# Where the probability tiles of an attention head are normalised: two of four per head moved to GpSimd

## The chip, the cores and the metric

The kernel runs on one core of one Trainium2 chip. The metric is the device time of one launch in microseconds (us). The median of three timed runs is compared; one further execution was taken with the hardware profiler, and all rows shown here come from that one.

The engines are named as in the profile: PE is TensorE (its matmuls; PEld is its weight loads), DVE is VectorE, ACT is ScalarE, POOL is GpSimd and SP is SyncE.

## The reference

One encoder layer for two independent groups of 512 tokens with 1024 features, in float32. The change touches one part of it only, the latent attention with 8 heads:

```
s = q_nope . k_nope + q_rope . k_rope        # per head, 512 x 512
p = softmax(s * scale, axis=-1)
o = p @ v                                    # v: 512 x 64 per head
```

Around it stand an input projection and a Fourier mix ahead of the heads, then the output projection, a cross-attention into 256 memory tokens, a SwiGLU and a final RMSNorm.

## The kernel before

Every engine has a program of its own; semaphores alone set the order between them. A matrix product is made of three matmuls on a rounded part (`hi`) and a remainder (`lo`) of each operand: ScalarE copies the `hi` out of PSUM or out of the loaded tile, VectorE or GpSimd subtracts it from the whole to give the `lo`.

The two token groups run one after the other (`for g in range(G)`). In each the 8 heads run as a software pipeline of slots; heads 1 to 4 stand in a hardware loop (`Fori`, two slots to a turn), the others are written out. The 512 x 512 probabilities of a head are four tiles of 128 queries x 512 keys, `prob[:, slot, t, :]` with t = 0 to 3, in one of two slots. In the slot of head h the engines do this, each in its own order:

- PE (`head_slot`): `head_probs` transposes the normalised tiles of head h into PSUM, block b = 0 and 1, each made of pieces of all four tiles (L1805); then the query and key transposes of head h+2 (L1787); the second half of the scores of head h+1; the transposes of blocks 2 and 3; the first half of the scores of head h+2; and `head_values`, eight matmuls (L1815, L1816).
- ACT: `y_low` of head h-1, the `hi` copies `pt_hi` of blocks 0 and 1, `act_hi` (the output of head h-1), `qt_hi` and `kt_hi` of head h+2, the exponentials of tiles 0 and 1 of head h+1, `pt_hi` of blocks 2 and 3, the exponentials of tiles 2 and 3, then its `head_normalise` (tile 1 of head h+1), then `v_st`. All copies go through one helper, line 776.
- DVE: `y_sum` of head h-1 (L1244), the first row maximum of head h+1 (L1221), `pt_lo` of blocks 0 and 1 (L1174), `qt_lo` and `kt_lo` of head h+2, the second maximum, `pt_lo` of blocks 2 and 3, then its `head_normalise` of head h+1: for each half a reciprocal of two row sums (L1229) that counts up `inverted`, and multiplications in place by it (L1233).
- POOL: staging copies of queries and keys for head h+4 or later (L667, L668), the remainder `act_lo` of the output of head h-1, the remainder of `v_st` of head h+1 (both L622).

Block 0 of `head_probs` waits until all four tiles are normalised: in the kernel before on `prob_ready`, three per head from DVE (tiles 0, 2, 3), and `prob_second`, one per head from ACT (tile 1).

Of the kernel before, what the change touches and what calls it, by code (L numbers as in the profile page):

```python
# [27 lines left out]
ALU = mybir.AluOpType  # L28
ACT = mybir.ActivationFunctionType
# [3 lines left out]
P = 128  # L33
# [40 lines left out]
def build(nc, x, mem, tables, ln_pair, w_in, q_norm_g, w_uq, kv_norm_g, w_ukv, w_fnet, w_out, ln_x_g,  # L74
          mem_norm_g, w_xq, w_xkv, w_xo, w_gate_up, w_down, final_norm_g, y):
    G, S, D = x.shape
# [6 lines left out]
    HEADS = 8  # L83
# [7 lines left out]
    T = S // P  # L91
# [66 lines left out]
    with ctx:  # L158
# [3 lines left out]
        def at(name, kb, shape, dt=F32):  # L162
            return nc.alloc_sbuf_tensor_at(name, shape, dt, offset=nc_base + int(kb * K))

        def sem(name):
            return ctx.enter_context(nc.semaphore(name))
# [51 lines left out]
        prob = at("prob", R + 44, [P, 2, T, S])  # L218
# [56 lines left out]
        rowinv = stats[:, 56:64]  # L275
# [47 lines left out]
        negated = Count(sem("negated"), 2 * HEADS)  # L323
        exps = Count(sem("exps"), T * HEADS, T)
        inverted = Count(sem("inverted"), 2 * HEADS)
        prob_ready = Count(sem("prob_ready"), (T - 1) * HEADS)
        prob_second = Count(sem("prob_second"), HEADS)
        t_full = Count(sem("t_full"), 5 * HEADS, 10)
        pt_hi_done = Count(sem("pt_hi_done"), T * HEADS)
        t_free = Count(sem("t_free"), 5 * HEADS, 2)  # L330
# [72 lines left out]
        scale = float(DQ) ** -0.5  # L403
# [213 lines left out]
        def _(pool):  # L617
# [3 lines left out]
            def sub(out, whole, hi):  # L621
                return nc.gpsimd.tensor_tensor(out, whole, hi.bitcast(F32), ALU.subtract)  # L622
# [7 lines left out]
            def weights_lo(g, name, start=0, stop=None):  # L630

                nk = next(p[1] for m, _, p in order if m == name)
                for w in range(W[name] + start, W[name] + (nk if stop is None else stop)):
                    weight_lo(g, w + RING)
# [8 lines left out]
            def odd_lo(g, c):  # L643
                pool.wait_ge(fodd_hi.sem, fodd_hi.at(g, c + 1))
                sub(f_lo[:, c, 2:4].rearrange("p k r c -> p (k r) c"), f_odd[:, c % 2],
                    f_hi[:, c, 2:4].rearrange("p k r c -> p (k r) c")).then_inc(f_ready.sem, 1)
# [14 lines left out]
            def stage(g, h):  # L661

                if not isinstance(h, int) or h > 0:
                    pool.wait_ge(qk_full.sem, qk_full.at(g, 2 * h))
                if isinstance(h, int):
                    nc.gpsimd.tensor_tensor(stats[:, 26:27], eps, eps, ALU.mult)
                nc.gpsimd.tensor_copy(q_st[:], q_tok[:, :, ds(h * DQ, DQ)]).then_inc(staged.sem, 1)  # L667
                nc.gpsimd.tensor_copy(k_st[:, :, 0:NOPE], kv_tok[:, :, ds(h * DKV, NOPE)]).then_inc(staged.sem, 1)  # L668

            def value_lo(g, h, slot):  # L670
                pool.wait_ge(vs_hi.sem, vs_hi.at(g, h + 1))
                sub(v_st[:, slot, :, DV:2 * DV], kv_tok[:, :, ds(h * DKV + NOPE, DV)],
                    v_st[:, slot, :, 0:DV]).then_inc(vs_ready.sem, 1)

            def head_out(g, h, pair, j, staging):

                pool.wait_ge(y_hi_done.sem, y_hi_done.at(g, h + 1))
                o = slice(DV * j, DV * j + DV)

                if staging:  # L680
                    pool.wait_ge(staged.sem, staged.at(g, 2 * (h + 4) + 2))
                else:
                    pool.wait_ge(vs_ready.sem, vs_ready.at(g, min(h + 2, HEADS)))
                sub(act_lo[o, pair, :], y_sum[o, :], act_hi[o, pair, :]).then_inc(y_ready.sem, 1)
                pool.wait_ge(y_ready.sem, y_ready.at(g, h + 1))

            for g in range(G):
                weights_lo(g, "u")
                for i in range(2):
                    weights_lo(g, f"z{i}", 0, 4)  # L690
                    odd_lo(g, 2 * i)
                    weights_lo(g, f"z{i}", 4, 6)
                    odd_lo(g, 2 * i + 1)
                    weights_lo(g, f"z{i}", 6, 8)
                rotate_key(g)
                weights_lo(g, "q0")
                weights_lo(g, "kv0")

                pool.wait_ge(psum_free.sem, psum_free.at(g, TEN["kv0"] + T))
                stage(g, 0)  # L700
                weights_lo(g, "kv1")
                value_lo(g, 0, 0)
                weights_lo(g, "q1")
                stage(g, 1)
                stage(g, 2)

                pool.wait_ge(qrot.sem, qrot.at(g, 12))
                stage(g, 3)
                value_lo(g, 1, 1)
                with pool.Fori(0, LOOPED) as i:  # L710
                    for j in range(2):
                        h = i * 2 + j + 1
                        stage(g, h + 3)
                        head_out(g, h - 1, i, j, True)
                        value_lo(g, h + 1, j)
                for h in range(1 + 2 * LOOPED, HEADS):
                    head_out(g, h - 1, (h - 1) // 2, (h - 1) % 2, False)
                    if h + 1 < HEADS:
                        value_lo(g, h + 1, (h + 1) % 2)
                head_out(g, HEADS - 1, PAIRS - 1, 1, False)  # L720
                for name in ("out0", "out1", "xk0", "xk1", "xv0", "xv1", "xq0", "xq1", "xo0", "xo1"):
                    weights_lo(g, name)
# [36 lines left out]
            for w in range(NW2):  # L759
                down_lo(w)  # L760
                i, c = divmod(w - 3, CHUNKS)
                if i == 5 and 2 <= c < 2 + T:
                    t = c - 2
# [10 lines left out]
        def _(act):  # L774
# [63 lines left out]
                                         bias=negmax[:, slot * T + t:slot * T + t + 1], scale=scale,  # L838
                                         accum_out=rowsum[:, slot * T + t:slot * T + t + 1]).then_inc(exps.sem, 1)

            def head_normalise(g, h, slot):

                c = slot * T + 1
                act.wait_ge(inverted.sem, inverted.at(g, 2 * h + 1))
                nc.scalar.activation(prob[:, slot, 1, :], prob[:, slot, 1, :], ACT.Copy,
                                     scale=rowinv[:, c:c + 1]).then_inc(prob_second.sem, 1)

            def head_prob_t(g, h, slot, b):
                act.wait_ge(t_full.sem, t_full.at(g, 5 * h + b + 1))
                copy(pt_hi[:, b, :], ps[:, TV_BANK + (5 * slot + b) % 2, :]).then_inc(pt_hi_done.sem, 1)  # L850
# [11 lines left out]
            def head_slot(g, h, slot, pair, first=False, scores=True, qk=True):  # L862

                if not first:
                    head_low(g, h - 1, 1 - slot)
                head_prob_t(g, h, slot, 0)
                head_prob_t(g, h, slot, 1)
                if not first:
                    head_out(g, h - 1, pair, 1 - slot)
                if qk:  # L870
                    head_qk(g, h + 2, slot)
                if scores:
                    head_exp(g, h + 1, 1 - slot, (0, 1))
                head_prob_t(g, h, slot, 2)
                head_prob_t(g, h, slot, 3)
                if scores:
                    head_exp(g, h + 1, 1 - slot, (2, 3))
                    head_normalise(g, h + 1, 1 - slot)
                    head_value(g, h + 1, 1 - slot)


# [14 lines left out]
            for g in range(G):  # L896
# [44 lines left out]
                weights_hi(g, "q1", CK, CQ)  # L941
                head_qk(g, 1, 1)
                head_exp(g, 0, 0)
                head_normalise(g, 0, 0)
                head_slot(g, 0, 0, 0, first=True)
                with act.Fori(0, LOOPED) as i:
                    for j in range(2):
# [194 lines left out]
            for w in range(NW2):  # L1142
                i, c = divmod(w, CHUNKS)
# [7 lines left out]
                if i == 5 and 4 <= c < 4 + T:  # L1151
                    t = c - 4
# [14 lines left out]
        def _(dve):  # L1167
# [57 lines left out]
            def head_normalise(g, h, slot):  # L1225
                for half in range(2):
                    o = slice(slot * T + 2 * half, slot * T + 2 * half + 2)
                    dve.wait_ge(exps.sem, exps.at(g, T * h + 2 * half + 2))
                    nc.vector.reciprocal(rowinv[:, o], rowsum[:, o]).then_inc(inverted.sem, 1)  # L1229
                    dve.wait_ge(inverted.sem, inverted.at(g, 2 * h + half + 1))  # L1230
                    for t in ((0,), (2, 3))[half]:
                        c = slot * T + t
                        nc.vector.tensor_scalar(prob[:, slot, t, :], prob[:, slot, t, :], rowinv[:, c:c + 1], None,  # L1233
                                                ALU.mult).then_inc(prob_ready.sem, 1)

            def head_prob_t(g, h, slot, half):
                for b in range(2 * half, 2 * half + 2):
# [425 lines left out]
            for w in range(NW2):  # L1663
                i, c = divmod(w, CHUNKS)
# [29 lines left out]
        def _(pe):  # L1694
# [102 lines left out]
                          True, True).then_inc(s_full.sem, 1)  # L1797

            def head_probs(g, h, slot, half):
                pe.wait_ge(prob_ready.sem, prob_ready.at(g, (T - 1) * (h + 1)))  # L1800
                pe.wait_ge(prob_second.sem, prob_second.at(g, h + 1))
                for b in range(2 * half, 2 * half + 2):
                    pe.wait_ge(t_free.sem, t_free.at(g, 5 * h + b - 1))
                    for t in range(T):
                        last = nc.tensor.transpose(ps[:, TV_BANK + (5 * slot + b) % 2, t * P:(t + 1) * P],  # L1805
                                                   prob[:, slot, t, b * P:(b + 1) * P], ident[:])
                    last.then_inc(t_full.sem, 1)
# [328 lines left out]
```

## Time and profile before

| | before |
|---|---|
| median of 3 runs (lowest to highest) | 1535.35 us (1534.1 to 1535.95) |
| time of the profiled execution | 1536.23 us |
| its span, first to last instruction | 1534.4 us |
| mean granted clock of TensorE | 0.974 |
| busy: PE, PEld | 1415.9 us (92%), 1182.3 us (77%) |
| busy: DVE, ACT, POOL | 868.3 us (57%), 670.4 us (44%), 720.5 us (47%) |

The span is the time between the first and the last instruction; the device time is a little longer. The busy shares are means over stages that differ much; the heads of the first group lie between about 130 and 214 us of the span, those of the second group between about 526 and 610 us. In rows of the timeline the first number is the start and the second the duration in us; `x8` merges eight instructions, and a bracket gives the idle time of the engine before the row and what ended it.

### The profile page before, as it was taken

What the parts mean: (1) busy time and instruction counts of PE and PEld (TensorE: products, weight loads), DVE (VectorE), ACT (ScalarE), POOL (GpSimd) and SP (SyncE); (2) the same over time, 40 slices, a digit from 0 to 9 for tenths busy, and PEclk for the clock granted to TensorE, in tenths of its full rate; (3) what the DMA queues carried; (4) which work ended last, traced back from release to release, by engine and by line L of the source; (5) the groups of instructions that cost most, each with busy time, mean ns of one, the idle gap of its engine ahead of it and who ended that gap; (6) DMA issues with size and microseconds to landing.
All of it is one profiled execution on the core that took longest, in us unless ns stands there. A gap on an engine that the chain in (4) does not pass through costs nothing. (4 is left out here: it accounts for less than half of the span.)

```text
span 1534.4 us, 19163 instructions
## 1 busy us (share of the span) xinstructions
PE 1415.9 (92%) x6928; PEld 1182.3 (77%) x6928; DVE 868.3 (57%) x1190; ACT 670.4 (44%) x1291; POOL 720.5 (47%) x584
## 2 busy tenths in 40 slices
PE   6998899999999988999998699999999997999767
PEld 4987678887889766888787488888888885886556
DVE  2557843224444695330636876666666654567886
ACT  4346855535325486553535423333333332434333
POOL 3443236841444432595145845555555542444452
PEclk9999999999999999999998899999999998999979
DMA  7311024522322200454152133233333337853213
GB/s 250 84 53 42 0 90 125 178 63 69 96 56 72 69 1 21 145 172 117 56 161 86 55 104 103 103 104 103 103 105 106 106 103 240 302 157 85 73 55 137
DMA packets 95641, 159.15 MB, mean 104 GB/s; under 512 B 8128, under 2 KB 40768, under 8 KB 95552
## 3 DMA queue, kind: packets, MB, share of 16 engines
q1 hardware_dynamic: 94976, 155.88, 31.7%
q10 hardware_dynamic: 576, 2.10, 0.4%
q8 instruction: 54, 0.88, 0.2%
q14 instruction: 35, 0.29, 0.1%
HBM read 129.37 MB, written 28.57 MB: 103 GB/s over the span
## 5 line engine op out<-in xcount | busy, mean ns | idle before, releaser
L622 POOL TENSOR_TENSOR w_lo<-w_raw,w_hi 128x512 fp32r<-128x512 f32 (+2 forms) x234 | 302.8, 1309 | 285.4 <-ACT w_hi L776 284.2
L776 ACT ACTIVATE w_hi<-w_raw 128x512 fp32r<-128x512 f32 (+2 forms) x234 | 139.1, 604 | 267.8 <-PE ps L1703 259.6
L1701 PE MATMUL ps<-h_hi_P,w_hi 128*128 128x512 f32 x616 | 241.9, 393 | 14.7 <-DVE gate L1556 10.8
L1702 PE MATMUL ps<-h_lo_P,w_hi 128*128 128x512 f32 x616 | 240.8, 391 | 0.0
L1703 PE MATMUL ps<-h_hi_P,w_lo 128*128 128x512 f32 x616 | 240.7, 391 | 0.0
L622 POOL TENSOR_TENSOR w_lo<-w_sum,w_hi 128x512 fp32r<-128x512 f32 x88 | 117.4, 1337 | 123.8 <-ACT w_hi L776 123.8
L622 POOL TENSOR_TENSOR w_lo<-a_raw,w_hi 128x512 fp32r<-128x512 f32 x77 | 102.3, 1329 | 149.9 <-ACT w_hi L776 149.9
L1701 PE MATMUL ps<-w_hi 128*128 128x512 f32 x308 | 126.3, 410 | 35.4 <-DVE w_lo L1174 24.3
L1701 PEld LDWEIGHTS ps<-h_hi_P,w_hi 128*128 128x128 f32 x616 | 116.4, 189 | 40.9 <-POOL w_lo L622 11.2
L1701 PE MATMUL ps<-w_hi,act_hi 128*128 128x512 f32 (+1 forms) x384 | 140.8, 367 | 1.6 <-issue 1.6
L1703 PE MATMUL ps<-w_hi,act_lo 128*128 128x512 f32 (+1 forms) x384 | 140.1, 365 | 0.0
L1702 PE MATMUL ps<-w_lo,act_hi 128*128 128x512 f32 (+1 forms) x384 | 140.1, 365 | 0.0
L1703 PEld LDWEIGHTS ps<-h_hi_P,w_lo 128*128 128x128 f32 x616 | 116.3, 189 | 24.5
L1702 PEld LDWEIGHTS ps<-h_lo_P,w_hi 128*128 128x128 f32 x616 | 116.5, 189 | 23.9
L1174 DVE TENSOR_TENSOR w_lo<-wd,w_hi 128x512 fp32r<-128x512 f32 x77 | 82.0, 1066 | 84.3 <-ACT w_hi L776 72.6
L1703 PE MATMUL ps<-w_hi,w_lo 128*128 128x512 f32 x308 | 123.2, 400 | 0.0
L1702 PE MATMUL ps<-w_lo,w_hi 128*128 128x512 f32 x308 | 123.1, 400 | 0.0
L622 POOL TENSOR_TENSOR w_lo<-gu_raw,w_hi 128x512 fp32r<-128x512 f32 x60 | 89.7, 1495 | 66.1 <-ACT w_hi L776 65.0
L776 ACT ACTIVATE w_hi<-w_sum 128x512 fp32r<-128x512 f32 x88 | 54.8, 626 | 123.0 <-PE ps L1703 79.3
L1701 PEld LDWEIGHTS ps<-w_hi 128*128 128x128 f32 x308 | 60.0, 195 | 59.5 <-issue 39.7
L776 ACT ACTIVATE w_hi<-wd 128x512 fp32r<-128x512 f32 x77 | 48.0, 623 | 84.9 <-DVE wd L1603 31.4
L776 ACT ACTIVATE w_hi<-a_raw 128x512 fp32r<-128x512 f32 x77 | 48.2, 626 | 82.0 <-PE ps L1703 66.8
(227 smaller groups left out, 3137.1 us busy)
## 6 DMA issues: line engine op xcount, KB each, us to landing
gu_raw<-in_w_gate_up SPq DMA_DIRECT2D x22, 1024.0 KB, 5.5
a_raw<-a_mem SPq DMA_DIRECT2D x77, 256.0 KB, 2.8
w_raw<-in_w_xkv SPq DMA_DIRECT2D x64, 256.0 KB, 3.0
a_mem<-down_sum SPq DMA_DIRECT2D x44, 256.0 KB, 2.6
wd<-in_w_down SPq DMA_DIRECT2D x44, 256.0 KB, 3.8
a_mem<-act_t SPq DMA_DIRECT2D x33, 256.0 KB, 2.1
w_raw<-in_w_out SPq DMA_DIRECT2D x32, 256.0 KB, 2.7
w_raw<-in_w_xq SPq DMA_DIRECT2D x32, 256.0 KB, 2.9
```

Source lines behind the costliest of these rows:

```text
L622: return nc.gpsimd.tensor_tensor(out, whole, hi.bitcast(F32), ALU.subtract)
L776: return nc.scalar.activation(out, in_, ACT.Copy)
L1174: return nc.vector.tensor_tensor(out, whole, hi.bitcast(F32), ALU.subtract)
L1701: nc.tensor.matmul(out, s_hi, m_hi, start=start, stop=False, skip_group_check=more)
L1702: nc.tensor.matmul(out, s_hi, m_lo, start=False, stop=False, skip_group_check=more)
L1703: return nc.tensor.matmul(out, s_lo, m_hi, start=False, stop=stop, skip_group_check=more)
```

## The change

Tile 0 and tile 2 stay with VectorE. Tile 3, which VectorE did, and tile 1, which ScalarE did, go to GpSimd, where each is a tensor-tensor multiplication in place by a broadcast column of `rowinv`. GpSimd does tile 1 behind the first reciprocal of a head and tile 3 behind the second. In its program the pair of the next head stands behind `head_out` and ahead of `value_lo`; the pairs of heads 0 and 1 stand around `stage(g, 3)`. The two semaphores are renamed, with two counts per head each, and TensorE waits for both.

```diff
-        prob_ready = Count(sem("prob_ready"), (T - 1) * HEADS)
-        prob_second = Count(sem("prob_second"), HEADS)
+        prob_even = Count(sem("prob_even"), 2 * HEADS)
+        prob_odd = Count(sem("prob_odd"), 2 * HEADS)
...
+            def head_normalise(g, h, slot):
+                for half in range(2):
+                    t = 2 * half + 1
+                    c = slot * T + t
+                    pool.wait_ge(inverted.sem, inverted.at(g, 2 * h + half + 1))
+                    nc.gpsimd.tensor_tensor(prob[:, slot, t, :], prob[:, slot, t, :],
+                                            rowinv[:, c:c + 1].broadcast_to([P, S]), ALU.mult).then_inc(prob_odd.sem, 1)
...
                 pool.wait_ge(qrot.sem, qrot.at(g, 12))
+                head_normalise(g, 0, 0)
                 stage(g, 3)
+                head_normalise(g, 1, 1)
                 value_lo(g, 1, 1)
...
                         head_out(g, h - 1, i, j, True)
+                        head_normalise(g, h + 1, j)
                         value_lo(g, h + 1, j)
...
                     if h + 1 < HEADS:
+                        head_normalise(g, h + 1, (h + 1) % 2)
                         value_lo(g, h + 1, (h + 1) % 2)
...
-            def head_normalise(g, h, slot):
-
-                c = slot * T + 1
-                act.wait_ge(inverted.sem, inverted.at(g, 2 * h + 1))
-                nc.scalar.activation(prob[:, slot, 1, :], prob[:, slot, 1, :], ACT.Copy,
-                                     scale=rowinv[:, c:c + 1]).then_inc(prob_second.sem, 1)
...
-                    for t in ((0,), (2, 3))[half]:
-                        c = slot * T + t
-                        nc.vector.tensor_scalar(prob[:, slot, t, :], prob[:, slot, t, :], rowinv[:, c:c + 1], None,
-                                                ALU.mult).then_inc(prob_ready.sem, 1)
+                    t = 2 * half
+                    c = slot * T + t
+                    nc.vector.tensor_scalar(prob[:, slot, t, :], prob[:, slot, t, :], rowinv[:, c:c + 1], None,
+                                            ALU.mult).then_inc(prob_even.sem, 1)
...
-                pe.wait_ge(prob_ready.sem, prob_ready.at(g, (T - 1) * (h + 1)))
-                pe.wait_ge(prob_second.sem, prob_second.at(g, h + 1))
+                pe.wait_ge(prob_even.sem, prob_even.at(g, 2 * (h + 1)))
+                pe.wait_ge(prob_odd.sem, prob_odd.at(g, 2 * (h + 1)))
```

## Rows read from the trace of the kernel before

**Rows 1.** Busy time of each engine in three stretches of the first group.

```profile
core 0: us, PE busy (x) PEld busy (x) DVE busy (x) ACT busy (x) POOL busy (x), PEclk, DMA share, GB/s
130.00:139.00 9.00, 7.04 (x25) 5.80 (x26) 8.03 (x18) 6.50 (x14) 0.32 (x2) 0.62 0.00 0
139.00:200.00 61.00, 53.09 (x282) 39.83 (x281) 54.92 (x106) 52.66 (x120) 17.04 (x23) 1.00 0.00 1
214.00:260.00 46.00, 45.21 (x248) 39.33 (x249) 16.09 (x18) 21.96 (x41) 27.47 (x20) 1.00 0.48 144
```

**Rows 2.** Timeline, end of the slot of head 1 and slot of head 2.

```profile
151.88 0.16 DVE L1229 RECIPROCAL stats<-stats 128x2 f32<-128x2 f32 x1
...
152.67 0.88 DVE L1233 TENSOR_SCALAR prob<-prob,stats 128x512 f32<-128x512 f32 x2
...
153.57 0.59 ACT L776 ACTIVATE y_low<-ps 64x512 f32<-64x512 f32 x1 [0.42 <-PE ps L1816]
...
153.69 0.65 PE L1805 MATMUL ps<-ident,prob 128*128 128x128 f32 x4 [0.16 <-DVE prob L1233]
154.19 0.68 DVE L1244 TENSOR_TENSOR y_sum<-ps,y_low 64x512 f32<-64x512 f32 x1 [0.64 <-ACT y_low L776]
...
154.93 0.66 PE L1805 MATMUL ps<-ident,prob 128*128 128x128 f32 x4 [0.60 <-DVE y_sum L1244]
...
155.62 0.60 ACT L776 ACTIVATE pt_hi<-ps 128x512 fp32r<-128x512 f32 x1 [0.65 <-PE ps L1805]
...
156.25 0.63 ACT L776 ACTIVATE act_hi<-y_sum 64x512 f32 x1
...
156.90 0.60 ACT L776 ACTIVATE qt_hi<-ps 96x512 fp32r<-96x512 f32 x1
...
157.53 0.69 DVE L1174 TENSOR_TENSOR qt_lo<-ps,qt_hi 96x512 fp32r<-96x512 f32 x1
...
161.28 0.15 DVE L1229 RECIPROCAL stats<-stats 128x2 f32<-128x2 f32 x1
```

**Rows 3.** Timeline, probabilities of head 7 in the first group.

```profile
198.15 0.88 DVE L1233 TENSOR_SCALAR prob<-prob,stats 128x512 f32<-128x512 f32 x2
...
201.62 1.03 PE L1805 MATMUL ps<-ident,prob 128*128 128x128 f32 x8
```

**Rows 4.** Instructions that write the tile prob, duration in ns (min/median/max).

```profile
L1233 DVE TENSOR_SCALAR prob<-prob,stats x48: 479/486/490, 133.2 to 594.6; 128x512 f32<-128x512 f32 x48
L845 ACT ACTIVATE prob<-prob,stats x16: 717/725/752, 133.6 to 593.9; 128x512 f32<-128x512 f32 x16
```

**Rows 5.** POOL's instructions by shape over the span: busy us, mean ns, idle before.

```profile
L622 POOL TENSOR_TENSOR v_st<-kv_tok,v_st 128x256 fp32r<-128x256 f32 x16 | 12.1, 759 | 54.4 <-ACT v_st L776 54.4
...
L622 POOL TENSOR_TENSOR act_lo<-y_sum,act_hi 64x512 f32 x8 | 10.2, 1271 | 2.1 <-POOL k_st L668 2.1
L766 POOL TENSOR_TENSOR x_res<-x_res,u_t 128x512 f32<-128x512 f32 x4 | 7.5, 1873 | 0.0
...
L667 POOL COPY q_st<-q_tok 128x384 f32<-128x384 f32 x8 | 4.0, 504 | 0.0
```

**Rows 6.** Timeline, a POOL instruction beside VectorE's multiplications, and one behind them.

```profile
143.37 0.88 DVE L1233 TENSOR_SCALAR prob<-prob,stats 128x512 f32<-128x512 f32 x2
143.47 0.41 ACT L776 ACTIVATE v_st<-kv_tok 128x256 fp32r<-128x256 f32 x1
...
143.96 0.87 POOL L622 TENSOR_TENSOR v_st<-kv_tok,v_st 128x256 fp32r<-128x256 f32 x1 [4.30 <-ACT v_st L776]
...
153.42 0.73 POOL L622 TENSOR_TENSOR v_st<-kv_tok,v_st 128x256 fp32r<-128x256 f32 x1 [3.60 <-ACT v_st L776]
```

**Rows 7.** Timeline, start of the slot of head 0, first group.

```profile
133.00 0.17 DVE L1229 RECIPROCAL stats<-stats 128x2 f32<-128x2 f32 x1
...
133.92 0.88 DVE L1233 TENSOR_SCALAR prob<-prob,stats 128x512 f32<-128x512 f32 x2
...
134.86 1.97 PE L1805 MATMUL ps<-ident,prob 128*128 128x128 f32 x8
```

More of the change, by code:

```diff
@@ L877, in head_slot @@
                     head_exp(g, h + 1, 1 - slot, (2, 3))
-                    head_normalise(g, h + 1, 1 - slot)
                     head_value(g, h + 1, 1 - slot)
@@ L943, in _ @@
                 head_exp(g, 0, 0)
-                head_normalise(g, 0, 0)
                 head_slot(g, 0, 0, 0, first=True)
```

## The prediction

> **What bounds the kernel now.** I read the page first. PE is busy for most of the span, so what counts is whether the change moves PE's work in the heads. The busy times by stretch [rows 1] say where PE has room. From 139 to 200 us, the slots of the heads, PE is busy 53.1 of 61 us, DVE 54.9 and ACT 52.7: no engine is full, so a ring of waits sets the pace. From 214 us, behind the heads, PE is busy 45.2 of 46 us: whatever the heads lose is lost for good. POOL works 17 of 61 us in the heads; it is free, but free is not the same as fast.
>
> Next I took the timeline of one slot and asked of each row what it waited for [rows 2]. The ring before: `y_sum` starts at 154.19; DVE then works without a gap (first maximum, `pt_lo`, `qt_lo` at 157.53 and on; no row of it carries an idle time) until the reciprocal at 161.28; PE's value matmuls and ACT's `y_low` run beside the end of that and release the next `y_sum`. The normalisation (from the reciprocal at 151.88 to 152.67 + 0.88 = 153.55) lies outside that ring, in the time in which DVE would wait for `y_low` anyway: DVE sits idle 0.64 us before `y_sum`. But it has an end of its own. PE starts block 0 at 153.69, 0.14 us behind the last multiplication, and block 1 at 154.93, released by `y_sum`. Behind block 1 ACT goes in order: `pt_hi` 155.62, `act_hi` 156.25, `qt_hi` 156.90, which ends at 157.50, and DVE's `qt_lo` starts at 157.53. So block 1 has no room at all, and block 0 has as much as PE's pause in front of block 1: four transposes need about 0.5 us of PE (eight take 1.03 in [rows 3]), so block 0 may start at 154.93 - 0.50 = 154.43 instead of 153.69 before anything moves: 0.74 us of room.
>
> **The change, part by part.**
>
> *Removed from ACT:* one activation of 0.725 us per head [rows 4]. It stands behind the last exponentials; behind it stand `v_st`, then `y_low`, and `y_low` waits for PE's value matmuls, 0.42 us at 153.57 [rows 2]. So the 0.725 us go into that wait: nothing. If ACT were late there, it would be worth up to 0.7 us a slot (a rival below).
>
> *Removed from DVE:* the third multiplication, 0.49 us alone [rows 4] and about 0.4 us in a row of two (0.88 - 0.49, [rows 2]). DVE then idles longer before `y_sum`, which waits for `y_low`: nothing.
>
> *Added to POOL:* two multiplications of 128x512 per head, of which the trace has no example with a broadcast operand. Upper neighbours: a two-input operation over 512 columns takes 1.27 us, one over 256 columns 0.76 on the mean; a slow case, two inputs beside other work, takes 1.87. Lower neighbour: a copy, one input, takes 0.50 for 384 columns, so by columns about 0.66 for 512 [rows 5]. I take 1.27 each: the instruction names two operands and differs from the subtraction only in its operator and in the column being repeated. That is 2.54 us alone.
>
> *Contention:* tile 1 will run on POOL while DVE multiplies tiles 0 and 2. The nearest row is POOL's `v_st` remainder: 0.87 us where its first 0.29 us lay beside DVE's multiplication (143.96 to 143.37 + 0.88 = 144.25), 0.73 us where it hardly touched one [rows 6]. So 0.14 us for one tail of a multiplication; for two whole ones I take 0.28 us. The bounds: nothing, and POOL standing still for both multiplications, 2 x 0.486 us [rows 4], less what of the first is over when POOL starts: 0.95 us. In the Trainium skill, "GPSIMD Engine Reference", section 1 (Specifications), says GpSimd's SBUF interfaces are shared with VectorE and contend with it when VectorE runs in a two-port mode; "VectorE: DVE Perf Modes" (perf-mode tier table) puts a float32 tensor_scalar in SBUF in such a mode. The trace agrees in direction with its 0.14 us; read as a full stop, the rule gives the heavy rival below, read as the row does, the forecast.
>
> So the pair takes P = 2 x 1.27 + 0.28 = 2.82 us from the first reciprocal on (range 2.54 to 3.49; 1.32 if the copy is the price). The second reciprocal comes right ahead of the multiplications at 152.67, before tile 1 is done on POOL, so it delays nothing.
>
> *Where it lands, slots of heads 1 to 5.* First reciprocal done 151.88 + 0.16 = 152.04; POOL starts 0.08 us later (it started 143.96 - 143.88 behind its releaser in [rows 6]); pair done 152.12 + 2.82 = 154.94; PE block 0 at 155.08 (the same 0.14 us) instead of 153.69. The room is 0.74, so block 1 starts at 155.08 + 0.50 = 155.58 instead of 154.93: **+0.65 us**. `pt_hi`, `act_hi`, `qt_hi`, `qt_lo` move with it, and behind `qt_lo` DVE has no gap until the next first reciprocal, which starts POOL's next pair. The ring now runs through POOL, and each slot is 0.65 us longer: P - 2.17. `pt_lo`, which DVE does before it, gives no cover: `qt_lo` is late whatever `pt_lo` does. At P = 2.54 it is +0.37, at 3.49 +1.32.
>
> *Slot of head 6.* There is no `qt_hi` any more; `act_hi` is followed by the exponentials of head 7 and by `pt_hi` of blocks 2 and 3, for which DVE's `pt_lo` waits in the same way. I count it like the five.
>
> *Slot of head 0.* Nothing covers it: PE waits for the tiles [rows 7], 133.92 + 0.88 = 134.80, and starts at 134.86. With the change: 133.00 + 0.17 + 0.08 + 2.82 + 0.06 = 136.13, **+1.27** (+0.99 at P = 2.54, +1.94 at 3.49).
>
> *Head 7.* PE first does a step of the output projection; it takes the tiles at 201.62, while they were ready at 199.03 [rows 3]. Ready 1.4 us later is still early: 0. Without that step it would cost the 1.4 us.
>
> *POOL's other work.* Behind the pair stands `value_lo` of the same head (0.73 us), needed only by the value matmuls at the end of the next slot; then the staging copies, which wait for PE's transposes of the next slot, and `act_lo`. No DMA issue stands in POOL's program, and none is moved on SP's. So nothing waits for POOL but PE.
>
> *Sum.* Per group 1.27 + 6 x 0.65 = 5.17 us, two groups 10.3 us. The profiled execution took 1536.23 us, 0.9 above the median: 1536.2 + 10.3 = 1546.5, against the median **1545.7 us**.
>
> **Rivals.**
>
> *Heavy contention.* POOL stands still during DVE's multiplications, or the broadcast multiplication costs what the 1.87 us row shows (P near 3.5 either way): (1.94 + 6 x 1.32) x 2 = 19.7 us, 1555 us. For it: a POOL row of 1.87 exists [rows 5]. Against: the 0.87 row, where the overlap cost half of itself. The clock adds to this side: in the stretch of head 0 TensorE was granted 0.62 on the mean, that is three quarters of it at the lower of its levels (1.2 of 2.4 GHz), and from 139 us on the upper one [rows 1]; a wait of 1.3 us more there may keep it low longer, 1 us per group if eight more transposes run at 1.97 instead of 1.03 us [rows 3, 7].
>
> *Hidden.* The repeated column is read like a scalar and a tile costs 0.66 us: P is 1.32, or about 1.6 with contention, below 2.17; the slots don't move, and head 0 starts within 0.1 us of before: 1535.3 us. The switch lies at P = 2.17, 1.09 us a tile. For it: the copy row. Against: two operands are named, and every two-input row of 512 columns in [rows 5] has 1.27 or more. The Trainium skill, "GPSIMD Engine Reference", section 4.1 (Engine selection), calls one-input work roughly line-rate and two-input work about twice as slow as VectorE, because of the shared read port; whether a repeated column counts as an input, neither it nor a row says.
>
> *Faster.* If `y_low` were late because of ACT, its 0.725 us would come off seven slots of each group: 10 us, 1525 us. It decides if `y_low` starts when ACT is free, and if POOL's pair is under 2.17. Against: `y_sum` waits for `y_low`, and `y_low` for PE, 0.42 us after ACT was done [rows 2].
>
> **How the numbers follow.** Forecast 0.60, its own range 1541.5 (P = 2.54: 6.4 us) to 1550; heavy 0.15; hidden 0.18; faster 0.07. The measurement tells 0.2% (3 us) from no change: slower 0.75, same 0.18, faster 0.07. The range from 1534.5 to 1552 takes in the forecast's own and most of hidden; it leaves out faster (0.07), a rest of hidden (0.03) and two thirds of heavy (0.10).
>
> **What would show it.** Two POOL multiplications per head, 1.3 to 1.6 us each, the first longer than the second; PE's block 0 released by POOL instead of DVE; block 1 directly behind block 0 and no longer released by `y_sum`; DVE with a gap of about 0.6 us before `qt_lo`, and 1 us or more before `y_sum`; first reciprocals 10.05 us apart instead of 161.28 - 151.88 = 9.40; everything behind the heads as before, shifted. I am wrong if the POOL tile takes under 1.09 us, if block 1 still waits for `y_sum`, or if the time lost in the heads comes back behind them.

## The result, and the profile after

The changed kernel takes 1550.32 us in the median (1549.0 to 1551.14) beside 1534.82 us for the kernel before (the three runs of the table above and a fourth): a ratio of 1.0100, 95% interval 1.0082 to 1.0117, or 15.5 us more. The forecast was 1545.7 us, 10.3 us more, with a range to 1552; 1550.32 lies just above the forecast's own part of that range, which ended at 1550. The sign held, and so did the forecast that the tiles come later than the slots have room for. The size was short by 5 us, and the way in which the time is lost on the engines is not the one that was forecast.

Busy time by engine on the page of the changed kernel (us, share of the span, instructions):

```profile
PE 1418.9 (92%) x6928; PEld 1182.6 (76%) x6928; DVE 879.6 (57%) x1174; ACT 660.1 (43%) x1275; POOL 757.0 (49%) x616
```

VectorE lost 16 instructions and yet is busy 11 us longer than before. The instructions that write the tile `prob`, changed kernel, duration in ns (min/median/max), say why; they answer to [rows 4]:

```profile
L1236 DVE TENSOR_SCALAR prob<-prob,stats x32: 486/1366/1370, 130.8 to 604.4; 128x512 f32<-128x512 f32 x32
L680 POOL TENSOR_TENSOR prob<-prob,stats x32: 1038/1042/1274, 130.9 to 605.2; 128x512 f32<-128x512 f32 x32
```

VectorE's multiplication, 0.49 us before without exception, now takes 1.37 us in the median; GpSimd's takes 1.04, less than the 1.27 us that the prediction gave it. The timeline of the changed kernel, end of the slot of head 1 and start of that of head 2, answers to [rows 2]:

```profile
152.05 0.15 DVE L1232 RECIPROCAL stats<-stats 128x2 f32<-128x2 f32 x1
...
152.24 1.37 DVE L1236 TENSOR_SCALAR prob<-prob,stats 128x512 f32<-128x512 f32 x1
152.28 1.04 POOL L680 TENSOR_TENSOR prob<-prob,stats 128x512 f32<-128x512 f32 x1 [2.31 <-DVE stats L1232]
...
153.53 0.15 DVE L1232 RECIPROCAL stats<-stats 128x2 f32<-128x2 f32 x1
153.72 1.37 DVE L1236 TENSOR_SCALAR prob<-prob,stats 128x512 f32<-128x512 f32 x1
153.74 0.59 ACT L788 ACTIVATE y_low<-ps 64x512 f32<-64x512 f32 x1 [1.04 <-PE ps L1819]
...
153.76 1.04 POOL L680 TENSOR_TENSOR prob<-prob,stats 128x512 f32<-128x512 f32 x1 [0.43 <-DVE stats L1232]
...
155.11 0.68 DVE L1247 TENSOR_TENSOR y_sum<-ps,y_low 64x512 f32<-64x512 f32 x1
155.21 1.30 PE L1808 MATMUL ps<-ident,prob 128*128 128x128 f32 x8 [1.51 <-DVE prob L1236]
...
157.82 0.59 ACT L788 ACTIVATE qt_hi<-ps 96x512 fp32r<-96x512 f32 x1
...
158.75 0.68 DVE L1177 TENSOR_TENSOR qt_lo<-ps,qt_hi 96x512 fp32r<-96x512 f32 x1
```

Read it pairwise. GpSimd starts 0.04 us behind VectorE and runs 1.04 us, to 153.32; VectorE's end is 153.61, 0.29 us behind that. The second reciprocal stands behind VectorE's multiplication in program order, so it comes 1.48 us behind the first instead of 0.60, GpSimd waits 0.43 us for it, and the same happens again. All four tiles are ready at 155.09, 2.89 us behind the end of the first reciprocal. TensorE then does blocks 0 and 1 in one go (x8), as forecast; what released it is VectorE, not GpSimd.

The same stall holds up `y_sum`, which stands behind the multiplications in VectorE's program. In [rows 2] VectorE waited 0.64 us for `y_low` there; now `y_low` is done at 154.33, and `y_sum` starts at 155.11, directly behind the last multiplication. `qt_lo` doesn't wait for `qt_hi` either: `qt_hi` is done at 158.41, and `qt_lo` follows `pt_lo` on VectorE at 158.75. In the slots of heads 1 to 5 VectorE has no pause of more than 0.06 us, but for one of 0.29 us ahead of `pt_lo` in the first group: it is VectorE that sets their pace now.

Where the 14.2 us between the two spans (1534.4 and 1548.6 us) went is found from five points of VectorE's timeline: the first reciprocal of each group, the last `y_sum` of each group, and the first addition behind the feed-forward part. The last `y_sum` of the second group and that addition, kernel before:

```profile
607.57 0.68 DVE L1244 TENSOR_TENSOR y_sum<-ps,y_low 64x512 f32<-64x512 f32 x1 [3.70 <-ACT y_low L776]
...
1338.30 2.47 DVE L1645 TENSOR_TENSOR x_res<-ps,x_res 128x512 f32<-128x512 f32 x4
```

and in the changed kernel:

```profile
619.40 0.69 DVE L1247 TENSOR_TENSOR y_sum<-ps,y_low 64x512 f32<-64x512 f32 x1 [3.72 <-ACT y_low L788]
...
1352.09 1.27 DVE L1648 TENSOR_TENSOR x_res<-ps,x_res 128x512 f32<-128x512 f32 x2
```

| stretch | before, us | after, us | difference |
|---|---|---|---|
| start to the first reciprocal, first group | 133.00 | 130.60 | -2.4 |
| heads, first group (to the last `y_sum`) | 78.51 | 85.98 | +7.5 |
| from there to the first reciprocal, second group | 317.62 | 317.54 | -0.1 |
| heads, second group | 78.44 | 85.28 | +6.8 |
| from there to the first addition behind the feed-forward part | 730.73 | 732.69 | +2.0 |
| from there to the end | 196.1 | 196.5 | +0.4 |

The heads give 14.3 us. Inside them, by the distances between first reciprocals (first and second group): the slot of head 0 grew by 2.0 and 1.75 us, the slots of heads 1 to 5 together by 3.7 and 3.3, that of head 6 by 0.2, and the time from the reciprocal of head 7 to the last `y_sum` by 1.6 and 1.6. The last one should have been nothing. The busy times by stretch, changed kernel (the granted clock of TensorE stands ahead of the last two columns), answer to [rows 1]:

```profile
130.00:139.00 9.00, 7.86 (x27) 6.32 (x26) 6.40 (x12) 4.93 (x12) 3.42 (x5) 0.50 0.00 0
139.00:205.00 66.00, 53.57 (x279) 40.58 (x278) 61.37 (x97) 46.76 (x109) 32.03 (x35) 0.97 0.00 1
200.00:204.00 4.00, 3.58 (x10) 2.83 (x11) 2.57 (x6) 1.87 (x7) 2.91 (x3) 0.61 0.01 4
```

At the first head the mean is 0.50, so all 9 us at the lower level (0.62 before), and between 200 and 204 us a low stretch appears that the kernel before does not have (1.00 from 139 to 200 us in [rows 1]). Before that, TensorE had waited 1.66 us for `pt_lo`; in the kernel before that wait is 1.47 us, and the clock stays at 1.00 behind it.

### The profile page after: what moved, and what is told of

It reads as the page before. It is cut to its first block and busy times, and to the rows that moved or that the text cites. A ratio compares the mean times of both kernels' runs of the same rounds, so it can differ in the third digit from the quotient of the medians.

```text
span 1548.6 us, 19173 instructions
## 1 busy us (share of the span) xinstructions
PE 1418.9 (92%) x6928; PEld 1182.6 (76%) x6928; DVE 879.6 (57%) x1174; ACT 660.1 (43%) x1275; POOL 757.0 (49%) x616
```

## The experiments

Two things had to be told apart: what the pair of engines does to each other, and what the lower clock adds. "Gap" below is the mean distance of the first reciprocals over the slots of heads 1 to 5 of one group, from VectorE's timeline; the kernel before has 9.30 us in the second group (9.29 in the first), the changed one 9.96 (10.03). The second group is used unless another is named: in the first, one slot of several kernels has a pause of 0.29 us more.

**One tile at a time.** ScalarE's tile alone on GpSimd, VectorE with the other three:

```diff
-                for half in range(2):
+                for half in range(1):
                     t = 2 * half + 1
...
-                    t = 2 * half
+                    for t in ((0,), (2, 3))[half]:
```

> Only ScalarE's tile (tile 1) goes to GpSimd; VectorE keeps tiles 0, 2 and 3. Theory A (the two engines' multiplications exclude each other: in the changed kernel VectorE's takes 1.37 us instead of 0.49 beside GpSimd's 1.04 us, and holds back the second reciprocal): the first VectorE multiplication becomes 1.37 us long, the other two stay at 0.4 to 0.5, the tiles are ready some 0.5 us sooner than in the changed kernel, each slot is 0.2 to 0.3 us longer than before: 1535 + 4 to 8 us. Rival B (GpSimd's own duration is the whole price, two tiles in turn): with one tile of 1.0 to 1.3 us the tiles are ready as early as before, 1535 +- 2 us.

Measured 1546.4 us beside 1537.43, ratio 1.0061 (1.0045 to 1.0078); gap 9.75. Theory A's picture came out (1.37 us for VectorE's first), and B, no change, is out: a single GpSimd multiplication of 1.04 us costs the slot 0.45 us, because it stretches VectorE's work ahead of the second reciprocal. The size is above the expected one (9.0 us instead of 4 to 8; 0.45 us a slot instead of 0.2 to 0.3): VectorE's other two take 1.15 us instead of 0.88, as the first of them lies beside GpSimd's `v_st` remainder.

VectorE's tile 3 alone on GpSimd, ScalarE with tile 1 as before:

```diff
-                for half in range(2):
+                for half in (1,):
...
+            def head_normalise(g, h, slot):
+                c = slot * T + 1
+                act.wait_ge(inverted.sem, inverted.at(g, 2 * h + 1))
+                nc.scalar.activation(prob[:, slot, 1, :], prob[:, slot, 1, :], ACT.Copy,
+                                     scale=rowinv[:, c:c + 1]).then_inc(prob_second.sem, 1)
```

> Only VectorE's tile 3 goes to GpSimd; ScalarE keeps tile 1, VectorE tiles 0 and 2. Theory A: the multiplication of tile 0 is undisturbed (0.49 us), the second reciprocal is on time, only tiles 2 and 3 exclude each other and are ready about 1.4 us behind the second reciprocal, 0.5 us later than before, inside the 0.74 us of room: slots unchanged, 0.5 us for the first head of each group: 1535 to 1537 us. Rival B: the same or less, so this run alone does not tell A from B; it tells both from the view that any multiplication on GpSimd costs its duration (then + 6 us or more).

Measured 1541.55 beside 1537.43, ratio 1.0034 (1.0021 to 1.0048). The slots are as expected, gap 9.30: here the stall (again 1.37 us for VectorE) comes behind the second reciprocal and fits in the room. But the whole is 4 to 5 us slower, not 0 to 2: the slot of head 0 is 0.3 and 1.4 us longer, and in the second group the end is the long one, 15.78 instead of 14.17 us. That part of the expectation failed, and it goes with the clock: in the second group the low stretch at the first head lasts 10.2 us, as in the changed kernel, and one of 3.4 us stands at the end of head 6; in the first group it is 6.8 us, as before, and there is none at head 6.

**Each engine's multiplications left out.**

```diff
-                    nc.vector.tensor_scalar(prob[:, slot, t, :], prob[:, slot, t, :], rowinv[:, c:c + 1], None,
-                                            ALU.mult).then_inc(prob_even.sem, 1)
...
-                pe.wait_ge(prob_even.sem, prob_even.at(g, 2 * (h + 1)))
```

> The changed kernel with VectorE's two multiplications left out (tiles 0 and 2 stay unnormalised), GpSimd's two as changed. Theory A: GpSimd's pair runs from the first reciprocal on without a wait for the second, about 2.5 us (2 x 1.27), ready 0.4 us sooner than in the changed kernel; VectorE is free for y_sum; slots 0.3 to 0.4 us longer than before, 1535 + 5 to 9 us. Rival B (GpSimd's own time is all that counts): within 2 us of the changed kernel, 1548 to 1552 us.

Measured 1543.96 beside 1537.43, ratio 1.0032 (1.0017 to 1.0046): B is out. The end of the slot of head 1 in this kernel:

```profile
154.79 0.15 DVE L1232 RECIPROCAL stats<-stats 128x2 f32<-128x2 f32 x1
...
155.03 2.04 POOL L680 TENSOR_TENSOR prob<-prob,stats 128x512 f32<-128x512 f32 x2 [2.31 <-DVE stats L1232]
...
157.19 1.36 PE L1803 MATMUL ps<-ident,prob 128*128 128x128 f32 x8 [0.75 <-POOL prob L680]
```

Alone, GpSimd does two tiles in 2.04 us, less than the 2.5 us expected and less than the 2.17 us at which the prediction put the switch. The gap is 9.30, as before: two multiplications on GpSimd are hidden in the slots if VectorE keeps out of the way. What is left, 1.8 us in the heads of each group, is in the slot of head 0 (11.2 us instead of 9.5 to 9.6). So the total fell into theory A's range for another reason than the expected 0.3 to 0.4 us a slot; about half of the 6.5 us lies outside the heads, in stretches that differ between executions (see the sum below).

```diff
-                    nc.gpsimd.tensor_tensor(prob[:, slot, t, :], prob[:, slot, t, :],
-                                            rowinv[:, c:c + 1].broadcast_to([P, S]), ALU.mult).then_inc(prob_odd.sem, 1)
...
-                pe.wait_ge(prob_odd.sem, prob_odd.at(g, 2 * (h + 1)))
```

> The changed kernel with GpSimd's two multiplications left out (tiles 1 and 3 stay unnormalised), VectorE's two as changed; so what is left is the relief of ScalarE (0.725 us a head) and of VectorE (one multiplication a head). Both theories, and the prediction: the relief is worth nothing in the slots, about 0.4 us for the first head of each group: 1533 to 1535.5 us. If ScalarE paced the slots: 1525 us.

Measured 1536.67 beside 1537.43, ratio 0.9996 (0.9986 to 1.0005). So the relief of ScalarE and VectorE, all that the change could give, is worth nothing in the slots, as the prediction had it; in the profile the slot of head 0 is 0.4 us shorter in each group, as expected, too little to tell in the whole. With half of the multiplications gone and nothing gained, a mere change of their place had nothing to win here.

**Who shuts out whom.** VectorE's multiplications as two-input operations:

```diff
-                    nc.vector.tensor_scalar(prob[:, slot, t, :], prob[:, slot, t, :], rowinv[:, c:c + 1], None,
-                                            ALU.mult).then_inc(prob_even.sem, 1)
+                    nc.vector.tensor_tensor(prob[:, slot, t, :], prob[:, slot, t, :],
+                                            rowinv[:, c:c + 1].broadcast_to([P, S]), ALU.mult).then_inc(prob_even.sem, 1)
```

> The changed kernel with VectorE's two multiplications written as tensor-tensor operations with a broadcast column, like GpSimd's. Theory A1 (what shuts the two out is the fast form of VectorE's tensor-scalar): the multiplications take about 0.7 us each, undisturbed, GpSimd's 1.0 to 1.3; the second reciprocal comes 0.9 instead of 1.5 us behind the first; ready 2.2 to 2.5 us behind the first reciprocal: slots 0 to 0.3 us longer than before, 1538 to 1543. Rival A2 (any VectorE operation with two inputs from SBUF shuts GpSimd out as well): VectorE's take 1.4 to 1.7 us beside GpSimd's, as slow as the changed kernel or slower, 1549 to 1553.

Measured 1552.52 beside 1535.77, ratio 1.0099 (1.0082 to 1.0116); gap 10.09 in the first group (in the second a low-clock stretch of 3.4 us fell into one slot). Timeline, one pair:

```profile
156.13 0.15 DVE L1232 RECIPROCAL stats<-stats 128x2 f32<-128x2 f32 x1
156.32 0.69 DVE L1236 TENSOR_TENSOR prob<-prob,stats 128x512 f32<-128x512 f32 x1
156.36 2.99 POOL L680 TENSOR_TENSOR prob<-prob,stats 128x512 f32<-128x512 f32 x2 [2.27 <-DVE stats L1232]
...
157.12 1.34 DVE L1236 TENSOR_TENSOR prob<-prob,stats 128x512 f32<-128x512 f32 x1
```

A1 is out. A2 has the time, but only half of the picture, for this form disturbs differently: VectorE's first keeps its 0.69 us, GpSimd's take about 1.5 us each, VectorE's second 1.34. The sum of the delays is no better.

Both reciprocals ahead of VectorE's multiplications:

```diff
                     dve.wait_ge(exps.sem, exps.at(g, T * h + 2 * half + 2))
                     nc.vector.reciprocal(rowinv[:, o], rowsum[:, o]).then_inc(inverted.sem, 1)
+                for half in range(2):
                     dve.wait_ge(inverted.sem, inverted.at(g, 2 * h + half + 1))
```

> The changed kernel with both reciprocals of a head ahead of VectorE's two multiplications, so that the second is no longer held back by a stalled multiplication. Theory A: GpSimd's second tile starts as soon as its first is done, 0.4 us sooner; VectorE's multiplications fit in behind; ready about 2.5 us behind the first reciprocal instead of 2.9: slots 0.2 to 0.4 us longer than before instead of 0.6, 3 to 5 us off the changed kernel, 1545 to 1548. Rival: VectorE's stall is merely moved, and the last multiplication ends as late: within 1.5 us of the changed kernel.

Measured 1545.32 beside 1535.77, ratio 1.0061 (1.0044 to 1.0079); gap 9.67. As theory A had it: held back by nothing but each other, the pairs end 2.58 us behind the first reciprocal instead of 2.89.

GpSimd started a little later:

```diff
                     pool.wait_ge(inverted.sem, inverted.at(g, 2 * h + half + 1))
+                    if half == 0:
+                        col = 64 + h if isinstance(h, int) else 80 + slot
+                        nc.gpsimd.tensor_tensor(stats[:, col:col + 1], eps, eps, ALU.mult)
```

> The changed kernel with a one-element operation (0.19 us) on GpSimd behind its wait and ahead of tile 1, so that GpSimd starts some 0.25 us behind VectorE's multiplication of tile 0 instead of 0.04. Theory A3 (whoever is first in keeps the other out, as at head 0, where VectorE was 0.11 us ahead and took 0.49): tile 0 takes 0.49 us, the second reciprocal is on time, GpSimd's first takes 1.2 to 1.3 and VectorE's second is the one that stalls, about 0.9 to 1.1; ready 2.5 us behind the first reciprocal: 2 to 5 us off the changed kernel, 1545 to 1548. Rival: VectorE's multiplication is stretched to 1.2 us or more wherever one of GpSimd lies beside it: as slow as the changed kernel or 1 to 2 us slower, 1550 to 1552.

Measured 1546.53 beside 1535.77, ratio 1.0068 (1.0052 to 1.0085); gap 9.65. Timeline, one pair:

```profile
154.89 0.15 DVE L1235 RECIPROCAL stats<-stats 128x2 f32<-128x2 f32 x1
155.08 0.52 DVE L1239 TENSOR_SCALAR prob<-prob,stats 128x512 f32<-128x512 f32 x1
155.12 0.19 POOL L682 TENSOR_TENSOR stats<-stats 128x1 f32<-128x1 f32 x1 [2.27 <-DVE stats L1235]
155.27 2.40 POOL L683 TENSOR_TENSOR prob<-prob,stats 128x512 f32<-128x512 f32 x2
155.52 0.15 DVE L1235 RECIPROCAL stats<-stats 128x2 f32<-128x2 f32 x1
155.70 1.07 DVE L1239 TENSOR_SCALAR prob<-prob,stats 128x512 f32<-128x512 f32 x1
```

With more work on GpSimd, the gap is shorter than in the changed kernel. VectorE, 0.19 us ahead, takes 0.52 us; its second, which finds GpSimd at work, 1.07. So it is the order of arrival that decides, theory A3, and the rival, by which VectorE is stretched wherever GpSimd lies beside it, is out. A lead of 0.04 us, as in the changed kernel, isn't enough.

**The clock.** The changed kernel with idle transposes on TensorE where it waits:

```diff
+            def fill(n):
+                for _ in range(n):
+                    nc.tensor.transpose(ps[:, QK_BANK[0], 0:P], ident[:], ident[:])
...
+                if isinstance(h, int) and h == 1 and half == 0:
+                    fill(20)
...
+                if half == 0 and not (isinstance(h, int) and h == HEADS - 1):
+                    fill(8 if isinstance(h, int) and h == 0 else 10)
...
+                if isinstance(h, int) and h == HEADS - 2:
+                    fill(12)
```

> The changed kernel with idle transposes of the identity on TensorE in its long waits (20 before the first scores of head 1, 8 or 10 before block 0 of heads 0 to 6, 12 before the value matmuls of head 6). Theory C (part of the loss is TensorE's clock: after the longer waits it was granted the lower level for 10.2 instead of 6.8 us at the first head and for 3.4 us more at head 6, in each group): both low stretches go, the first gap between reciprocals falls from 11.3 to 11.6 back to 10 or less and the end behind head 7 from 15.8 to 14.2 us: 3 to 6 us off the changed kernel, 1544 to 1547. Rival: the lower level has nothing to do with the waits, or costs nothing on this path: within 1.5 us of the changed kernel.

Measured 1546.71 beside 1535.77, ratio 1.0069 (1.0052 to 1.0086). Busy times by stretch in this kernel:

```profile
130.00:139.00 9.00, 8.57 (x63) 7.75 (x64) 7.84 (x18) 6.14 (x17) 3.43 (x5) 1.00 0.00 0
139.00:205.00 66.00, 61.36 (x360) 48.84 (x358) 61.29 (x97) 47.06 (x111) 32.10 (x35) 1.00 0.00 1
```

The gap stays at 9.97, but the clock is 1.00 through the heads of the first group; in the second a low stretch of 3.4 us is left at the first head, and none behind it. The end behind head 7 is 14.1 us again in both groups, and the slot of head 0 takes 9.1 and 10.2 us instead of 11.6 and 11.25. The heads are 4.2 and 2.7 us shorter than in the changed kernel. Theory C holds for what the low clock costs. In this execution the start and the stretch between the groups took 1.6 us more each, so that its span is only 3.6 us shorter. Part of the 20 idle transposes came too late: they held the scores back until 132.26 us, while the first exponential was done at 130.89.

The same in the kernel before, better placed (14 transposes ahead of the wait for `qk_free`, 5 behind it, 6 before block 0 of head 0, 10 before the value matmuls of head 6; the last two places are left out here):

```diff
+                if first:
+                    fill(14, TV_BANK)
                 pe.wait_ge(qk_free.sem, qk_free.at(g, 2 * h + 2))
+                if first:
+                    fill(5)
...
```

> The kernel before, with idle transposes of the identity on TensorE where it waits at the first head (14 and 5 around the query and key remainders of head 1, 6 before block 0 of head 0) and at head 6 (10 before its value matmuls). Theory C: the 6.8 us at the lower clock at the first head of each group go, and the eight transposes of block 0 and 1 take 1.0 instead of 2.0 us: 1 to 1.5 us per group, 1532 to 1534 us. Rival (the lower level costs nothing on this path, or the idle transposes come in the way): 1535 to 1536.5.

Measured 1537.51 beside 1537.56, ratio 0.9997 (0.9987 to 1.0007). In its profile the slot of head 0 falls to 8.1 us in both groups and the heads to 77.0 us, 1.5 us less per group, as expected; the whole did not get faster. In that execution the start took 3.7 us longer, and the stretches between the groups and behind the heads 1.5 and 1.9 us, each with a low-clock stretch that the profile of the kernel before doesn't have. Whether the 3 us are given back regularly or drowned by a start that differs by up to 6 us (130.6 to 136.7 us to the first reciprocal in these profiles) stays open.

**Two controls.** All four tiles on VectorE, in the kernel before:

```diff
-                    for t in ((0,), (2, 3))[half]:
+                    for t in ((0, 1), (2, 3))[half]:
...
```

> The kernel before with ScalarE's tile normalised by VectorE too, all four there. By the 0.74 us of room that block 0 has, the tiles are ready 0.4 us later, which is hidden in the slots; at the first head of each group it costs 0.4 us: 1535 to 1537 us. If VectorE paced the slots as a whole, 0.4 us in each of seven slots of two groups: 1541 us.

Measured 1539.49 beside 1537.56, ratio 1.0008 (0.9999 to 1.0017); gap 9.35. The room is there, and used to the end: VectorE's four multiplications take longer than expected, the tiles are ready 2.19 to 2.31 us behind the first reciprocal instead of 1.51, and the slots grow by 0.05 us.

The changed kernel once more, without a change:

> The changed kernel once more, beside the two others: 1548 to 1552 us; the two low-clock stretches per group (about 10 us at the first head, 3.4 us at head 6) come again, if they follow from the waits and not from the one execution that was profiled.

Measured 1553.53 beside 1537.56, ratio 1.0104 (1.0088 to 1.0119). Heads 85.8 and 85.2 us, both ends 15.8 us: both low stretches came again in both groups. The median is above the expected 1552, as that of the kernel before, beside it, is above 1535.35.

## Why the prediction held, and where it was short

**The room: right; the ring: another one.** The prediction put the slot's growth at P - 2.17 us, with P counted from GpSimd's start, so 2.25 us from the end of the first reciprocal. Taking for each kernel the time from the end of a first reciprocal to the end of the last multiplication on either engine, in the slot shown or its like:

| kernel | tiles ready after, us | minus 2.25 | gap measured minus before, us |
|---|---|---|---|
| GpSimd alone (VectorE's left out) | 2.13 | hidden | 0.0 |
| tile 3 alone on GpSimd | 2.01 | hidden | 0.0 |
| both reciprocals first | 2.58 | 0.33 | 0.36 |
| GpSimd later | 2.63 | 0.38 | 0.35 |
| tile 1 alone on GpSimd | 2.67 | 0.42 | 0.45 |
| changed kernel | 2.89 | 0.64 | 0.66 |
| VectorE with two inputs | 3.07 | 0.82 | 0.80 |

So the room is shown, and the slots of heads 1 to 5 grew by 0.66 us in the second group and 0.73 in the first, where 0.65 was forecast. But two rooms of nearly one size lie here, and the table can't tell them apart: the 0.74 us of block 0, and the 0.64 to 0.72 us for which VectorE waited ahead of `y_sum`, so that a multiplication on VectorE may end 2.15 to 2.23 us behind the first reciprocal. The last multiplication is GpSimd's in the kernels "GpSimd later" and "VectorE with two inputs"; there the ring is the forecast one, through GpSimd, `pt_hi`, `act_hi`, `qt_hi` and `qt_lo`. The slot of head 1 with GpSimd later: `y_sum` waits for `y_low`, `qt_lo` for `qt_hi`.

```profile
147.69 0.68 DVE L1250 TENSOR_TENSOR y_sum<-ps,y_low 64x512 f32<-64x512 f32 x1 [0.49 <-ACT y_low L791]
...
151.14 0.69 DVE L1180 TENSOR_TENSOR qt_lo<-ps,qt_hi 96x512 fp32r<-96x512 f32 x1 [0.19 <-ACT qt_hi L791]
```

In the changed kernel, with tile 1 alone and with both reciprocals first, the last one is VectorE's, neither wait is there, and the ring is VectorE's own work: reciprocals, stalled multiplications, `y_sum` and all that follows it in order. The prediction says that VectorE "idles longer before `y_sum`", and books nothing there. Of the prediction's signs, the blocks in one go and the distance of the reciprocals came. Block 0 released by GpSimd, the gap of 0.6 us ahead of `qt_lo` and that of 1 us ahead of `y_sum` did not, and "I am wrong if the POOL tile takes under 1.09 us" came true with 1.04.

**The price of the pair: right in sum by luck.** 2 x 1.27 + 0.28 = 2.82 us was forecast, 2.81 measured from the same point (2.89 less 0.08); two errors cancelled. For one, a multiplication by a repeated column takes 1.04 us alone, not 1.27, so without contention the change would have been hidden in the slots: of the two bounds, the copy's 0.66 and the two-input 1.27, the price lay between, below the switch at 1.09. For the other, contention was not 0.28 us on GpSimd: it stretched VectorE's multiplications from 0.49 to 1.37 us, and with them the second reciprocal, about 0.8 us in all over the 2.04 of GpSimd alone. The step that failed is the contention: it was booked on GpSimd's multiplications alone, and of the second reciprocal the prediction says "so it delays nothing"; it came 1.48 us behind the first instead of 0.60. In the Trainium skill, "GPSIMD Engine Reference", section 1 (Specifications) names the shared interfaces and the contention; the trace agrees, with 0.49 us that became 1.37. The runs show that it is VectorE that waits in the changed kernel's slots of heads 1 to 5; at heads 0, 6 and 7, where it is 0.11 us ahead, GpSimd's first takes 1.27 us instead of 1.04, and then VectorE's second 0.95 to 1.07. (Two slips that change little: the lower end of the forecast's own range is 1541.8 by its own 6.4 us, not 1541.5, and two multiplications at the 1.87 us of a row are 3.74 us, not near 3.5.)

**Head 0: short.** Forecast 1.27, measured 2.0 and 1.75 us. TensorE took block 0 at 133.47, 2.87 us behind the start of the first reciprocal instead of 1.86 in [rows 7]: 1.0 us for the wait itself. The rest is the second row maximum, which waits 1.0 and 0.8 us longer for TensorE's scores; it goes with the lower clock, which the prediction had only among the rivals. Keeping TensorE busy took 2.5 and 1.0 us off this slot.

**Head 7: mis-sized.** Its tiles are indeed covered by the output projection. But at the end of head 6 the lower clock came over the value matmuls and the first matmuls of that projection, 1.6 us in each group that no term of the sum held. It went away with the idle transposes. What brings it is not shown: it came in all four groups of the two profiles of the changed kernel, in one group of two with one tile on GpSimd (either) and with GpSimd later, and in none with two inputs on VectorE, where TensorE's wait for `pt_lo` is longer (1.89 us in the first group instead of 1.66).

**Head 6: over.** 0.65 forecast, 0.2 measured. In this slot VectorE's first multiplication isn't stalled, and the tiles are ready 2.60 us behind the first reciprocal instead of 2.89. The loss shows where the prediction put it, as a wait of 0.20 us of `pt_lo` of blocks 2 and 3.

**The sum.** Slots of heads 1 to 6 at 7.3 us (forecast 7.8), head 0 at 3.8 (2.5), the ends 3.2 (0). The other +2.0 us, up to the first addition behind the feed-forward part, stands beside -2.4 us at the start in the same pair of executions. It came again, 1.7 us, in the second profile of the changed kernel, but the change alone does not decide it: in the thirteen profiles this stretch takes either 730.1 to 730.8 or 732.1 to 732.7 us, the longer time also in the kernel before with idle transposes, the shorter one with GpSimd later, where both tiles are on GpSimd. If the two kernels with idle transposes are set beside each other, the heads differ by 4.8 and 5.7 us, 10.5 in sum, where 10.3 was forecast for the whole; their idle transposes are placed differently, and one stretch of 3.4 us at the lower clock is left in the changed one, so this is an estimate of the loss at the upper clock. That ScalarE's and VectorE's relief is worth nothing in the slots is shown by the run without GpSimd's multiplications.

## What to carry to other kernels

Before a step is moved to an idle engine, find in the timeline the room of its last consumer and that of each engine that it may hold up: here 0.74 us ahead of block 0 and 0.64 to 0.72 us ahead of `y_sum` told, to a few hundredths, which of seven variants cost time. That a sum comes out doesn't show its terms: look which wait is there and which is gone. Then ask what the moved work shares with the engine that it leaves: GpSimd and VectorE on float32 tiles in SBUF took turns, so two halves done side by side ended later than all four on VectorE alone (2.89 beside 2.19 to 2.31 us), and what stood in order behind the stalled instruction (a reciprocal of 0.15 us) carried the delay on. Where TensorE waits longer, the time can be lost twice, once as a wait and once more as clock; when it is, these runs don't tell.

## What the hardware showed that was not expected

- Order of arrival between VectorE's multiplication by a column (128x512, float32, in place) and GpSimd's: 0.04 us ahead, VectorE still lost (0.49 became 1.37 us, ending 0.29 us behind GpSimd); 0.11 us ahead, at heads 0, 6 and 7, it kept its 0.49, and 0.19 us ahead its 0.52.
- A GpSimd tensor-tensor operation with a repeated column takes 1.04 us over 512 columns (two in 2.04), one with two full operands 1.27 [rows 5]. Beside VectorE's two-input form it takes about 1.5.
- In both groups and in both profiled executions of the changed kernel TensorE was granted the lower level for 3.4 us at the end of head 6, after waits of 1.1 to 1.7 us per slot, and not there in the kernel before; with idle transposes in those waits it stayed at the upper one. Longer waits alone don't do it: with two inputs on VectorE they are 1.6 and 1.9 us in that slot, and the clock stayed up.
